# Sixteen rows of expert gathers: one block of top-k per row and a gather order with a lag of three, in place of eleven interleaved pieces and a head of four

### What is the reference?

```python
def chunk(zc):                       # 128 tokens
    q = (zc @ peer_wq).reshape(PEER_CHUNK, PEER_HEADS, 2, PEER_HALF)
    s1 = jnp.einsum('chd,hkd->chk', q[:, :, 0], k1)
    s2 = jnp.einsum('chd,hkd->chk', q[:, :, 1], k2)
    v1, i1 = lax.top_k(s1, PEER_TOPK)
    v2, i2 = lax.top_k(s2, PEER_TOPK)
    cand = (v1[..., :, None] + v2[..., None, :]).reshape(..., 256)
    cand_idx = (i1[..., :, None] * PEER_N_KEYS + i2[..., None, :]).reshape(..., 256)
    top_s, top_pos = lax.top_k(cand, PEER_TOPK)
    expert = jnp.take_along_axis(cand_idx, top_pos, axis=-1)
    gate = jax.nn.softmax(top_s, axis=-1)
    u = jnp.take(peer_u, expert, axis=0)
    act = jax.nn.gelu(jnp.einsum('chkd,cd->chk', u, zc))
    v = jnp.take(peer_v, expert, axis=0)
    return jnp.einsum('chk,chkd->cd', gate * act, v)
```

### What was edited?

`choose` is one block again, in four parts that run one behind the other. The experts of row 1 are now chosen before the loop, in the stage of the last projection (panels 5 to 7), and in the loop the whole block for row r+2 stands behind the weights of row r. The indices of row r+1 are copied before the 13th u product of row r (k = 12) and no longer after the 16th. GpSimd issues u gather k-3 of row r+1 behind v gather k of row r; before, it issued the first four u gathers behind v gather 3, and from then on u gather k behind v gather k. ScalarE takes the exponentials of row r+2 behind the 16 diagonals of row r.

```diff
-            HEAD = 4
+            LAG = 3
             def gather_row(r, par, last=False):
-                for k in range(TOPK):
-                    gather(peer_v, vbuf, v_landed, v_free, r, par, k)
-                    if k >= HEAD - 1 and not last:
-                        for ahead in range(HEAD) if k == HEAD - 1 else (k,):
-                            gather_u(r + 1, 1 - par, ahead)
+                for k in range(TOPK + LAG):
+                    if k < TOPK:
+                        gather(peer_v, vbuf, v_landed, v_free, r, par, k)
+                    if k >= LAG and not last:
+                        gather_u(r + 1, 1 - par, k - LAG)
...
             expo(0, 1)
+            expo(1, 2)
...
-                        expo(1 - par, r + 2)
...
                             a.activation(diag[:, s, :], identh[:], ACT.Copy, scale=wk[:, par, k:k + 1]).then_inc(diag_ready[s], 1)
+                        expo(par, r + 3)
...
-            def choose(r, par, before, piece):
-                steps = [(0, 3, 6, 8, 11, 14, 17, 20, 22, 24, 26)[piece]]
+            def choose(r, par, before, parts=range(4)):
+                steps = [(0, 6, 11, 17)[parts[0]]]
...
-                if 1 <= j <= 4:
-                    v.wait_ge(S["sc_evac"], 1)
-                    for piece in ((0, 1), (2, 3), (4, 5), (6, 7, 8, 9, 10))[j - 1]:
-                        choose(0, 0, 0, piece)
-                if j == 4:
-                    do(v.tensor_copy(idx[:, 0, :], expf[:]))
-                    v.sem_inc(S["idx_ready"], 1)
+                if j >= 1:
+                    v.wait_ge(S["sc_evac"], 1 if j < 5 else 2)
+                    for part in {1: (0,), 2: (1,), 3: (2,), 4: (3,), 5: (4,), 6: (5, 6), 7: (7,)}[j]:
+                        r = part // 4
+                        choose(r, r, CHOOSE * r, (part % 4,))
+                        if part == 3:
+                            do(v.tensor_copy(idx[:, r, :], expf[:]))
+                            v.sem_inc(S["idx_ready"], 1)
             v.wait_ge(S["sc_zero"], 1)
-            v.wait_ge(S["sc_evac"], PEER_HEADS)
...
                         for k in range(TOPK):
                             s = k % 4
-                            if k <= 10:
-                                choose(r + 1, 1 - par, r * CHOOSE + CHOOSE, k)
+                            if k == TOPK - 4:
+                                v.wait_ge(v_free[3], r * 4 + 1)
+                                v.tensor_copy(idx[:, 1 - par, :], expf[:]).then_inc(S["idx_ready"], 1)
+                                v.wait_ge(S["idx_ready"], r + 2)
                             v.wait_ge(u_landed[s], r * 64 + 16 * (k // 4 + 1))
...
-                        v.wait_ge(v_free[3], r * 4 + 1)
-                        v.tensor_copy(idx[:, 1 - par, :], expf[:]).then_inc(S["idx_ready"], 1)
-                        v.wait_ge(S["idx_ready"], r + 2)
...
                         v.scalar_tensor_tensor(wk[:, par, :], ath[:, par, :], 1.0, agx[:, par, :], op0=ALU.add, op1=ALU.mult)\
                             .then_inc(S["w_ready"], 1)
+                        v.wait_ge(S["sc_evac"], PEER_HEADS)
+                        choose(r + 2, par, r * CHOOSE + 2 * CHOOSE)
```

More of the change, by code:

```diff
@@ L1406, in token_norm @@
                     .then_inc(S["znat_ready"], 1)
-            CHOOSE = 28
-            def choose(r, par, before, piece):
-                steps = [(0, 3, 6, 8, 11, 14, 17, 20, 22, 24, 26)[piece]]
+            def choose(r, par, before, parts=range(4)):
+                steps = [(0, 6, 11, 17)[parts[0]]]
                 def step(ins):
@@ L1418, in step, with top16 @@
                     v.nop(nofuse=True)
-                def best8(values, best, at):
+                if 0 in parts:
+                    step(v.tensor_copy(row, scores[:, bass.ds(r, 1)].rearrange("p a s k -> p (a s) k")))
+                def top16(values, spare, best, at):
                     step(v.max(best[:, 0:8], values))
                     step(v.max_index(at[:, 0:8], best[:, 0:8], values))
-                def next8(values, spare, best, at):
                     step(v.match_replace(spare, best[:, 0:8], values, LOWEST))
@@ L1427, in next8 @@
                     step(v.max_index(at[:, 8:16], best[:, 8:16], spare))
[L1429 to L1449, removed]
+                for s in range(2):
+                    if s in parts:
+                        top16(row[:, s, :], row2[:, s, :], tv[:, s, :], ti_u[:, s, :])
+                if 2 in parts:
                     step(v.tensor_tensor(cand, tv[:, 0, :].unsqueeze(2).to_broadcast([P, TOPK, TOPK]),
                                          tv[:, 1, :].unsqueeze(1).to_broadcast([P, TOPK, TOPK]), ALU.add))
-                    best8(flat, top[:, par, :], pos[:])
-                if piece == 5:
-                    next8(flat, flat2, top[:, par, :], pos[:])
+                    flat, flat2 = (c.rearrange("p a b -> p (a b)") for c in (cand, cand2))
+                    top16(flat, flat2, top[:, par, :], pos[:])
                     v.tensor_scalar(nm[:, par:par + 1], top[:, par, 0:1], -1.0, None, ALU.mult).then_inc(S["top_ready"], 1)
-                if piece == 6:
+                if 3 in parts:
                     step(v.tensor_copy(ti_f[:], ti_u[:]))
@@ L1459, in choose @@
                     step(v.tensor_scalar(posab[:, 1, :], pos[:], 15, None, ALU.bitwise_and))
-                if piece == 7:
                     step(v.tensor_copy(posf[:], posab[:]))
[L1462 to L1470, removed]
+                    for s in range(2):
+                        step(v.tensor_tensor(cand, posf[:, s, :].unsqueeze(2).to_broadcast([P, TOPK, TOPK]),
+                                             iota16[:].unsqueeze(1).to_broadcast([P, TOPK, TOPK]), ALU.is_equal))
+                        step(v.tensor_tensor(cand, cand, ti_f[:, s, :].unsqueeze(1).to_broadcast([P, TOPK, TOPK]), ALU.mult))
+                        step(v.tensor_reduce(pick[:, s, :], cand, AX.X, ALU.add))
                     step(v.scalar_tensor_tensor(expf[:], pick[:, 0, :], float(KEYS), pick[:, 1, :], op0=ALU.mult, op1=ALU.add))
+                return steps[0]
+            CHOOSE = 28
             for j in range(8):
```

### Where does the old version spend its time?

The page is one execution under the profiler, slowest core; times in us unless marked ns, Lnnn a source line. Parts: engine busy times, 40 slices in busy tenths (PEclk is TensorE's granted clock), DMA queues, the critical chain, the costliest instruction groups (busy, mean ns, idle before and its releaser), DMA issues.

```text
span 2631.6 us, 33040 instructions
## 1 busy us (share of the span) xinstructions
PE 2246.4 (85%) x12212; PEld 1636.2 (62%) x12212; DVE 1512.8 (57%) x2143; ACT 694.7 (26%) x1149; POOL 784.2 (30%) x658
## 2 busy tenths in 40 slices
PE   7999999999999999899837777777777777777778
PEld 7999999999999989899813232332322223332323
DVE  4445655546556587746675565546665556665560
ACT  5434544444444345435200010000100000000001
POOL 3000000000001444020154464434554455554451
PEclk9999999999999999999969999999999999999999
DMA  9534444455667544464599999999999999999996
GB/s 260 191 112 145 142 145 140 137 176 171 211 192 218 162 150 161 138 214 145 178 362 418 422 405 403 407 414 412 405 413 415 413 421 422 422 421 422 422 422 244
DMA packets 280703, 754.60 MB, mean 287 GB/s; under 512 B 11968, under 2 KB 213152, under 8 KB 213792
## 3 DMA queue, kind: packets, MB, share of 16 engines
q0 software_dynamic: 74432, 539.07, 50.3%
q1 hardware_dynamic: 205936, 214.23, 26.0%
q10 hardware_dynamic: 240, 0.07, 0.0%
HBM read 751.22 MB, written 2.10 MB: 286 GB/s over the span
## 4 chain that ended last, share of the span: by engine, by line
PE 55%; DMA 31%; issue 6%; DVE 4%; POOL 3%; ACT 1%; POOLq 0%; DVEq 0%; SPq 0%; ACTq 0%
PE PS L1568 40%; DMA EX<-in_peer_v,idx 22%; PE PS L1886 9%; DMA RAW<-in_peer_u,idx 8%; POOL RAW L595 2%; POOL EX L595 1%; PE PS L1703 1%; DVE WL L991 1%; DVE EX L1509 1%; PE PS L1623 1%; PE PS L1681 1%; PE PS L1691 0%; PE PS L1803 0%; DVE XL L1001 0%; PE PS L1705 0%
## 5 line engine op out<-in xcount | busy, mean ns | idle before, releaser
L1886 PE MATMUL PS<-EX,RK 128*128 128x512 f32 x2048 | 973.0, 626 | 343.3 <-DMA EX<-in_peer_v,idx 251.4
L1886 PEld LDWEIGHTS PS<-EX,RK 128*128 128x128 f32 x2048 | 392.1, 199 | 923.5 <-issue 798.9
L1509 DVE CUSTOM_DVE_ANT_0 EX<-RAW,RZ 128x2048 f32<-128x2048 f32 x256 | 586.8, 2293 | 462.9 <-DMA RAW<-in_peer_u,idx 447.5
L1568 PE MATMUL PS<-XH,WH 128*128 128x256 f32 x3024 | 839.2, 286 | 11.7 <-DVE WL L991 8.1
L1568 PE MATMUL PS<-XH,WL 128*128 128x256 f32 x3024 | 832.6, 284 | 0.0
L1568 PE MATMUL PS<-XL,WH 128*128 128x256 f32 x3024 | 761.4, 284 | 5.0 <-DVE XL L1001 3.1
L991 DVE TENSOR_TENSOR WL<-RAW,WH 128x1024 fp32r<-128x1024 f32 x380 | 480.1, 1275 | 415.2 <-ACT WH L643 412.7
L1568 PEld LDWEIGHTS PS<-XH,WH 128*128 128x128 f32 x3024 | 582.0, 192 | 15.8 <-issue 9.7
L1568 PEld LDWEIGHTS PS<-XH,WL 128*128 128x128 f32 x3024 | 582.2, 193 | 0.0
L643 ACT ACTIVATE WH<-RAW 128x1024 fp32r<-128x1024 f32 x380 | 400.2, 1058 | 566.4 <-PE PS L1568 566.4
L1568 PEld LDWEIGHTS PS<-XL,WH 128*128 128x128 f32 x3024 | 539.5, 192 | 5.9 <-DVE XL L1001 3.5
(11 more groups left out here) (316 smaller groups left out, 1142.2 us busy)
## 6 DMA issues: line engine op xcount, KB each, us to landing
RAW<-in_w_in SPq DMA_DIRECT2D x110, 1024.0 KB, 5.2
RAW<-in_w_out SPq DMA_DIRECT2D x32, 1024.0 KB, 5.4
RAW<-in_w_ple_gate SPq DMA_DIRECT2D x16, 1024.0 KB, 5.4
RAW<-in_peer_wq SPq DMA_DIRECT2D x16, 1024.0 KB, 5.4
RAW<-in_w_up_a SPq DMA_DIRECT2D x8, 1024.0 KB, 5.3
RAW<-in_w_up_b SPq DMA_DIRECT2D x8, 1024.0 KB, 5.4
RAW<-in_peer_u,idx POOLq DMA_INDIRECT x256, 13.1
EX<-in_peer_v,idx POOLq DMA_INDIRECT x256, 12.8
```

What stands on the lines that cost most here:

```text
L1509: v.tensor_tensor_reduce(out=junk[k % 2], in0=ubuf[s], in1=znat[:, hf, :], scale=1.0, scalar=0.0, op0=ALU.mult, op1=ALU.add, accum_out=act ...
L1568: ins = mm(o[:, t, :], w[:, q, k, c], x[:, n, :], start=(begins and k == t == m == 0), stop=(ends and k == QUARTER_KT - 1 and m == len(pai ...
L1886: ins = mm(bank(4 * hf + c), diag[:, s, :], vbuf[s][:, 512 * c:512 * (c + 1)], start=False, stop=True, skip_group_check=True)
```

### What were the times without the change?

| | |
|---|---|
| median of 3 runs | 2631.13 us (2629.83 to 2633.51) |
| the profiled execution | 2633.51 us, span 2631.6 us |
| busy share of the span | PE 85%, DVE 57%, POOL 30%, ACT 26% |
| DMA queue of the gathers (q0) | 539.07 MB, 50.3% of 16 engines' span |
| granted TensorE clock, mean | 0.968 |

### What was expected?

The prediction took the loop of rows to be bound by the DMA engines at 422 GB/s. It summed 2631 - 7 (start) + 38 (row ends) - 17 (loss replaced) = 2645 us, range 2612 to 2662, slower 0.55.

### Faster or slower?

Run time went up by 1.2%.

The changed kernel takes 2663.27 us (2657.48 to 2665.34), the kernel before beside it 2630.48 us: a ratio of 1.012, 95% interval 1.0104 to 1.0136, about 33 us slower. The profiled execution of the changed kernel took 2671.37 us, span 2669.6 us, so its trace shows some 8 us more than the median.

A forecast was written before the change was run, and what follows sets the result against it.

The forecast's parts named there:

- moving `choose` takes nothing off the steady path: Loop of rows: DMA-bound at 422 GB/s with PE and VectorE idle beside it, so moving `choose` saves nothing there.
- The start gets about 7 us shorter: Row 0: without the pieces of `choose` on VectorE, 16 products come nearly at the gathers' pace, about 7 us less.
- five outstanding gathers do not bridge the wait for v gather 4: Row's end: 12.4 us of transfers outstanding, while v gather 4 moves data about 14 us after the last u landing.
- The way to the other side: Row ends: five gathers just bridge the gap, all rows run at 79.5 us, kernel takes 2604 us; faster given 0.30.
- The gap and the thin queue around it: Row's end: lost transfers while v gather 4 waits, put at 2.5 us per row over 15 rows, +38 us.
- The credit: Row ends: of 21 us the kernel before lost there in all, about 17 us counted as replaced by the new loss.
- The chain up to the issue of v gather 4: Row's end: 10.3 us from the last u product's start, with that product delayed by an estimated 1.2 us.
- The 2.5 us that the prediction then allowed until data moves: Row's end: allowance for issue and start of transfer, putting v gather 4's data about 14 us after the last u landing.
- The index copy delays the last u product by 1.2 us: Row's end: the copy waits for TensorE's last v product, delaying the last u product by an estimated 1.2 us.

### Why the prediction had the direction and missed the size

The forecast was 2645 us, 14 us more than before; measured were 2663.27 us, 33 us more.

The main cause of the 33 us: at the end of each row the new order leaves only five gathers (v 0 to 3 of the row and u 0 of the next, counted from 0; 5 x 2.49 = 12.4 us of transfers) ahead of v gather 4, which waits for the whole chain from the last u product over the weights and the diagonal to TensorE's first product. Every later gather stands behind it in GpSimd's one stream, and the DMA runs dry. In the 12 us that begin 6 us behind a row's weights it moved 281 GB/s, where 422 is full (means over row ends 2 to 15 of the profiled execution): 4.0 us of transfers are missing in each row, against 0.1 us in the kernel before (418 GB/s). Shown from both sides: the order put alone into the kernel before cost 26.7 us (2657.68 us against 2631.01), and with u gathers 1 to 3 issued ahead of v gather 4 the otherwise changed kernel was level with the kernel before (2630.87 against 2631.55 us), with 418 GB/s in those windows.

Point by point:

- "The loop is bound by the DMA, and moving `choose` takes nothing off the steady path": right. Over the 15 rows the DMA moved 401 GB/s after and 416 before, and no engine's busy share rose.
- "The start gets about 7 us shorter": right in sign; the first weights came 5.4 us earlier (1346.1 against 1351.5 us).
- "At the row's end five outstanding gathers do not bridge the wait for v gather 4": right, and it is the cause. The way to the other side, that they just do, is excluded by the 4.0 us that are missing.
- "The gap and the thin queue around it cost 2.5 us per row, 38 us, of which 17 us replace what was lost before": the 2.5 us are the term that failed. Measured are 4.0 us a row, in a profiled execution that is 8 us (0.5 us a row) slower than the median. The rows took 43.3 us more in the profiled execution (1256.5 against 1213.2 us), about 38 us by the medians (32.8 + 5.4), where the sum had 38 - 17 = 21. With 4.0 us in place of 2.5 the same sum gives 2631 - 7 + 60 - 17 = 2667 us. The credit is not what failed: of the 83.8 - 79.5 = 4.3 us that a row lost against full transfers, 4.0 lie in that one place, so nearly all that the kernel before lost is replaced.
- Both parts of the 2.5 us were too small. The gap had been put at 14 - 12.4 = 1.6 us; v gather 4 landed 4.8 us behind u gather 0 on average, where gathers without a gap land 2.49 us apart, so the gap is 2.3 us. That left 0.9 us for the thin queue, in which transfers run again but not at the full rate; the rest of the 4.0 us is 1.7.
- The chain up to the issue of v gather 4 was nearly right: put at 10.3 + 1.2 = 11.5 us from the landing of the last u gather, measured at 11.8 on average (10.9 to 12.4). The 2.5 us that the prediction then allowed until data moves came from no row. From its issue v gather 4 took 5.4 us to land, 2.9 more than its 2.49 us of transfers, and meanwhile the DMA stood nearly still (8 and 0 GB/s in two windows of 1 us at one row end).
- A slow first product was in the chain from the outset, without the prediction naming it. In the row of the kernel before from which the 10.3 us were read, the first product held its buffer for 5.4 us, at a granted clock of 0.69; in the changed kernel, behind 11.0 us without work, it was 6.1 us on average. With TensorE kept busy by products of zero in that gap it was 3.7 us at 13 of 14 row ends, 1.5 us of transfers a row were missing, and the kernel took 2636.73 us, 26.5 us less: most of the loss hangs on those 2.4 us a row, because five gathers nearly bridge the rest.
- "The index copy delays the last u product by 1.2 us": it made VectorE wait 4.0 us for TensorE's last v product, and the last u product then began 1.0 us behind the landing of its gather. With the copy back at the row's end the kernel took 2654.69 us, 8.6 us less by the medians, or 0.6 us a row; the ranges of the two overlap, so this size is uncertain.
- That `choose` as one block is harmless holds only with the new order. With the block but the old order the kernel took 2673.82 us, 43 us over the kernel before: there u gather 4 waited behind v gather 4 for the first u product, which stood behind the block, and GpSimd was held for 9.88 us. With the new order the block and the earlier start together made no difference that can be told from the spread (2654.69 against 2657.68 us).

The clock explains how long the hole is, not that there is one: with three more gathers ahead of the wait, the kernel has no loss though the clock still falls to 0.56 before the first product. Left open is why the thin queue behind v gather 4 costs 1.7 us a row, and why the kernel before moved 412 GB/s from its second row's weights to its eleventh's and 422 from there to the last.

### What carries over to other kernels?

Where one engine issues all gathers in order, count at every turn of the loop what is outstanding ahead of the first issue that waits for a long chain: transfers of that many gathers must be longer than the chain, here 12.4 us against some 15. Count the chain to the moment when data moves, not to the issue: here 2.9 us lay between the two. And look at how long the first work behind an idle time takes: here the chain held a first product of some 6 us that took 3.7 where TensorE was kept busy. An order of issues and the place of a block of work on the engine that frees the buffers are to be judged together: here each one alone cost 27 and 43 us, the two together 24 (33 with the index copy moved as well), and with four gathers ahead nothing.

### What was not expected of the hardware?

Work that computes nothing paid: 9.6 us of products of zero per row on TensorE, behind which the first product took 3.7 us and not 6.1, gave back 26.5 us in a loop that the DMA bounds.
